# Summing the squares behind the even mixer's output rows on VectorE, with one matmul per sub-tile for the mean

**Profiler page.** One profiled execution on the slowest core, in us unless ns is written; L12 is line 12 of the kernel. 1 busy time (PEld: TensorE's weight loads), 2 busy tenths in 40 slices (PEclk: granted clock), 3 DMA queues, 4 the chain that ended last, 5 costly groups with the idle time before them and its releaser, 6 DMA issues.

```text
span 2414.3 us, 42425 instructions; the slowest of 8 cores (2411.5 to 2414.3 us)
## 1 busy us (share of the span) xinstructions
PE 2324.4 (96%) x15519; PEld 1478.1 (61%) x15536; DVE 899.7 (37%) x1810; ACT 628.2 (26%) x1448; POOL 291.0 (12%) x513
## 2 busy tenths in 40 slices
PE   6999999999999997999999999989999999979998
PEld 3555655666666665666656665556666666656665
DVE  3222587522242226222432238762223322362224
ACT  4111154311121114212231114432111211151111
POOL 1001143000100000001000013400000001030000
PEclk9999999999999998999999999999999999989999
DMA  7538432444444442434564534354443544334442
GB/s 166 82 60 139 62 44 42 72 78 75 75 70 80 72 78 45 97 67 77 106 150 68 91 58 72 55 71 71 70 70 54 97 68 72 54 62 80 68 73 75
DMA packets 68408, 184.96 MB, mean 77 GB/s; under 512 B 9616, under 2 KB 18256, under 8 KB 67920
## 3 DMA queue, kind: packets, MB, share of 16 engines
q0 software_dynamic: 53568, 157.34, 40.5%
q1 hardware_dynamic: 14640, 24.90, 3.5%
HBM read 329.58 MB, written 11.99 MB: 141 GB/s over the span
## 4 chain that ended last, share of the span: by engine, by line
PE 85%; DVE 8%; issue 3%; ACT 2%; DMA 1%; DVEq 0%; ACTq 0%; SPq 0%; POOL 0%; POOLq 0%
PE ps_gupair L311 68%; PE ps_bk L311 17%; DVE sb_hT L708 2%; DVE sb_st L807 1%; DVE sb_rp L775 1%; DMA sb_wring<-wgu 1%; DVE sb_xs L882 1%; DMA sb_xs<-xin 0%; DVE sb_reg L833 0%; DVE sb_xs L716 0%; DVEq L281 0%; DVE sb_ovl L757 0%; DVE sb_xs L682 0%; ACT sb_sqr L533 0%; DVE sb_rp L771 0%
## 5 line engine op out<-in xcount | busy, mean ns | idle before, releaser
L311 PE MATMUL ps_gupair<-sb_hT,sb_wring 128*128 128x384 bf16 (+4 forms) x8688 | 1338.9, 317 | 8.7 <-DVE sb_hT L708 4.8
L311 PEld LDWEIGHTS ps_gupair<-sb_hT,sb_wring 128*128 128x128 bf16 x8688 | 852.6, 98 | 490.3 <-issue 21.8
L675 DVE TENSOR_TENSOR sb_ovl<-sb_rp,ps_gupair 128x384 bf16<-128x384 f32 (+4 forms) x528 | 279.2, 529 | 971.6 <-PE ps_gupair L311 967.2
L526 ACT ACTIVATE sb_rp<-ps_gupair 128x384 f32<-128x384 f32 (+4 forms) x528 | 248.2, 470 | 994.3 <-PE ps_gupair L311 994.0
L311 PE MATMUL ps_bk<-sb_ovl,sb_wring 128*128 128x384 bf16 (+4 forms) x2312 | 374.5, 315 | 2.0 <-DVE sb_xs L876 2.0
L311 PE MATMUL ps_gupair<-sb_ovl,sb_wring 128*128 128x384 bf16 (+4 forms) x2312 | 374.4, 315 | 1.1 <-DVE sb_xs L876 0.5
L311 PEld LDWEIGHTS ps_bk<-sb_ovl,sb_wring 128*128 128x128 bf16 x2312 | 226.1, 98 | 127.5 <-issue 3.2
L311 PEld LDWEIGHTS ps_gupair<-sb_ovl,sb_wring 128*128 128x128 bf16 x2312 | 226.1, 98 | 126.3 <-issue 1.7
L910 POOL DMA_DIRECT2D sb_wring<-wgu x176 | 93.6, 533 | 1208.8 <-PE ps_gupair L311 1068.3
L545 ACT ACTIVATE sb_rp<-sb_xs 128x384 f32<-128x384 f32 (+4 forms) x168 | 84.2, 501 | 430.5 <-DVE sb_xs L682 430.3
L708 DVE SCALAR_TENSOR_TENSOR sb_hT<-sb_xs,sb_cst,ps_bk 128x384 bf16<-128x384 f32 (+4 forms) x280 | 148.7, 584 | 28.7 <-ACT ps_bk L555 28.5
(11 more groups left out here) (122 smaller groups left out, 824.3 us busy)
## 6 DMA issues: line engine op xcount, KB each, us to landing
sb_wring<-wgu POOLq DMA_DIRECT2D x176, 512.0 KB, 5.9
sb_wring<-wd POOLq DMA_DIRECT2D x128, 352.0 KB, 5.4
sb_wring<-wmi POOLq DMA_DIRECT2D x46, 256.0 KB, 5.6
sb_wring<-wmo POOLq DMA_DIRECT2D x16, 256.0 KB, 4.5
sb_xs<-xin SPq DMA_DIRECT2D x4, 768.0 KB, 17.7
y_main<-sb_xs SPq DMA_DIRECT2D x8, 384.0 KB, 2.5
sb_xs<-xin SPq DMA_DIRECT2D x4, 400.0 KB, 7.7
sb_xs<-xin SPq DMA_DIRECT2D x1, 1536.0 KB, 6.3
```

Source lines behind the costliest of these rows:

```text
L311: return self.e.matmul(out, lhsT=lhsT, rhs=rhs, start=start, stop=stop)
L526: self.e.activation(out=M.rp[:, sl.i, 0:n], in_=M.bank[ug.i][:, 0:n], func=AF.Silu).then_inc(S.silu.h, S.silu.tick((g.i, f, j, s.idx)))
L675: self.e.tensor_tensor(out=M.aT[:, j, s.c0:s.c1], in0=M.rp[:, sl.i, 0:n], in1=M.bank[uu.i][:, 0:n], op=ALU.mult).then_inc(S.a.h, S.a.tick( ...
```

**Old kernel.**

- Time, median of 3 runs: 2416.18 us (2416.05 to 2417.04)
- Profiled execution, its own time: 2415.87 us
- Its span on the slowest core: 2414.3 us
- TensorE (PE) busy: 2324.4 us, 96%
- VectorE (DVE) busy: 899.7 us, 37%
- ScalarE (ACT) busy: 628.2 us, 26%
- Granted TensorE clock, mean of the cores: 0.989 to 0.990
- Chain that ended last, share of TensorE: 85%

**Reference program.**

```python
def rmsnorm(x, g):
    xf = x.astype(jnp.float32)
    y = xf * lax.rsqrt(jnp.mean(xf * xf, axis=-1, keepdims=True) + RMS_EPS)
    return (y * g.astype(jnp.float32)).astype(x.dtype)
...
for layer in range(DEPTH):
    x = x + 0.5 * swiglu(rmsnorm(x, g[0]), ...)
    h = rmsnorm(x, g[1])
    if layer % 2 == 0:
        ...                                   # attention and short convolution
        mix = jnp.concatenate([att, gate_b * conv], axis=-1) @ mix_w_out[i]
    else:
        ...                                   # pooling mixer
    x = x + mix
    x = x + 0.5 * swiglu(rmsnorm(x, g[2]), ...)
```

**Patch.** The even mixer calls `rows_out` with `presum=True`. The squares then go to `sb_rp`, whose four slots the next FFN also uses for its SiLU results, so the FFN's first use of each slot waits for the last sum of squares.

```diff
@@ def ffn
         self.rps = [Use(i, None) for i in range(4)]
+        if self.part is not None:
+            for u in self.rps:
+                u.rel = S.part, self.part
@@ def mixer
-        self.rows_out(msubs, msubs, (4, 4), lambda m: self.w1024(M.wmo[m]), free, row, add, nxt, nxt.hs)
+        self.rows_out(msubs, msubs, (4, 4), lambda m: self.w1024(M.wmo[m]), free, row, add, nxt, nxt.hs, presum=True)
```

**Effect.** The edit cost 1.5% of the run time.

The changed kernel takes 2453.44 us (median) against 2416.9 us for the kernel before: 1.0151 times as long, 95% interval 1.0135 to 1.0167, or 36.5 us more. The profiled execution took 2451.98 us, its span on the slowest core is 2450.4 us, against 2414.3 us.

A forecast was written before the change was run, and what follows sets the result against it. The prediction took VectorE's program-order chain in the even mixer's output stage as the new limit. With +3.8 and +12 us, written as about +15.5, in the second group and nearly the same in the first, +30 together, it forecast 2446 us, range 2436 to 2454.

The forecast's parts named there:

- VectorE's serial chain: Even mixer's output stage: add, wait for ScalarE's square, second add; about 1.87 us per 384-column row, 1.66 for 320.
- a row's eight matmuls: Even mixer's output rows: about 1.3 us of TensorE, too short to hide VectorE's work, unlike the down projection's 22 matmuls.
- the first part of the stage: Second group, even mixer's output stage: nine rows at a mean of 1.80 instead of 1.38 us, +3.8 us.
- the second part: Second group's last twelve rows, sixteen normalisations and 3.5 us of holdup: about 34 us, 30 against 17.9 before, +12 us.
- The lead: End of the second group's stage: TensorE can get some 4 us ahead into the next FFN.
- the first group should pay nearly the same: First group's output stage: nearly the second group's about +15.5 us, +30 us for both together.
- The prediction's way to the other side: Two banks and next FFN's lead hide the chain, only the matmuls' 6.8 us count: about 2409.5 us; chance of faster 0.04.
- The matmuls taken out: 42 of the 48 matmuls with the ones matrix, at 0.162 us each: 6.8 us of TensorE's time removed.

**Why the prediction was right, and where it was off.**

The time came out 7 us above the forecast of 2446 us, just inside its range.

The main cause. Running in program order, VectorE must wait for ScalarE to square an output row before it may add the next one, and with the added operations this makes a row longer on VectorE than its eight matmuls are on TensorE. In the trace of the changed kernel one row reads: residual add at 1619.48 us, square at 1620.18, add of the square at 1620.81 after 0.77 us of idle, next residual add at 1621.28, so 1.80 us against 1.38 us on the mean before. That this is the cause is shown by a kernel in which only the order was changed: with the same square and add put behind the next row's residual add (the late add), it took 2429.51 us in place of 2453.44, and 24 of the 36.5 us lost came back.

Point by point:

- The prediction said that VectorE's serial chain, at about 1.87 us for a 384-column row, would replace TensorE as the limit. Right: in the changed kernel consecutive 384-column rows come 1.87 us apart (residual adds at 1633.74 and 1635.61 us).
- It said that a row's eight matmuls, about 1.3 us, are too few to hide an add, the wait for the square and a second add. Right, and it takes both the wait and the work: the wait put into the old kernel without the added work took 2425.67 us, 9 us more than before; the added work without the wait in each row, in the kernel with the late add, cost 12.8 us; together they cost 36.5 us, some 15 us more than the sum of the two. Up to 6 us of these 15 belong to the place of the statistics (below), which the kernel with the wait alone left as it was.
- For the second group it forecast +3.8 us in the first part of the stage; from the fourth to the thirteenth residual add the time went from 12.45 to 16.07 us, +3.6 us. For the second part it forecast +12 us; from that add to the third SiLU product of the next FFN's second sub-tile it went from 34.07 us (1610.71 to 1644.78) to 46.11 us (1633.74 to 1679.85), +12.0 us. Its parts hold too: VectorE's last twelve rows with their normalisations, put at about 34 us, took 33.8 (1633.74 to 1667.54). The lead that TensorE was to get into the next FFN, estimated at 4 us, was 2.8 us of matmuls, and 1.1 us more because TensorE need not wait for the last square. (The two terms make 15.8 us, not the 15.5 that the prediction wrote.)
- The term that was off: "the first group should pay nearly the same". It paid 18.6 us, the second 15.4 us. The first part of the stage cost it about as much, +3.7 us for the nine rows (11.91 to 15.65 us). The second part cost it 15.2 us, from 29.93 us (440.53 to 470.46) to 45.09 us (444.83 to 489.92), where the second group lost 12.0 us. About 1.6 us of the difference are TensorE's clock, which the prediction left out: after 3.68 us of idle and eight matmuls the granted clock was 0.50 from about 477.2 to 480.6 us, in the next FFN, where TensorE runs back to back. From the second step of that FFN to the third SiLU product on its second sub-tile the slowest core took 13.97 us (475.95 to 489.92), core 1, whose clock stayed at 1.00 there, 12.37 us (474.84 to 487.21). Another 0.7 us, an estimate, is the lead, as the first group's FFN starts on a sub-tile of 272 columns: 16 matmuls in 2.02 us, against 2.76 us in the second group. The remaining 0.9 us between the groups was not traced. Some 2 us of the difference of the spans lie outside the two stages, 0.8 us of them ahead of the first, where both kernels do the same work; their cause stays open.
- The prediction's way to the other side was that the two PSUM banks and the next FFN's lead hide the chain. They did not, and more room ahead of TensorE does not help: with a third bank for the output rows the kernel took 2452.75 us. The Trainium skill, "Perfetto Trace Analysis", section "Optimization Strategy", says that the same gap repeating on the engine that should be saturated can mean too few buffers. Here gaps of 0.17 to 0.73 us in row after row on TensorE look just like that, and the run decides against it: the engine that frees the banks was itself the limit.
- The statistics, which the change moves one row forward and which hold a square up behind a table load (3.34 us of idle on VectorE where 0.77 is usual), are a lesser part: moved back alone, the kernel took 2447.31 us. Moved back together with the late add it took 2430.44 us, no less than with the late add alone (2429.51 us); but there a square stood behind the statistics again (3.69 us of idle on VectorE), so what their place is worth once the rows no longer wait is not shown.
- The matmuls taken out are worth something once nothing else holds the rows: with the late add the first part of the second group's stage took 11.30 us, less than the 12.45 us of the old kernel. But the second part has 16 normalisations between the rows, and there VectorE of the late-add kernel was busy without a gap for 7 us on end (1626.1 to 1633.1 us). With the added operations cut to 16 columns (most of the sum is then left out) this kernel took 2421.43 us, so some 7 of its 12.8 us are their time (some 1 us of it as a stretch of half clock in the first group's next FFN, which is gone with the short adds). The last 5.4 us stay open: 2.3 us lie in the first group's stage, 0.7 us in the second's, the rest outside the two.

**What to carry to other kernels.**

Copying a scheme from one loop to another copies its chain: squares summed on VectorE are hidden under 22 matmuls a row, where VectorE waits 1.80 us for TensorE, and cost 36.5 us under 8. Before moving work off the busy engine, add up one iteration on the engine that receives it, waits in program order included, and set that against the iteration of the engine that gives it away. If it does not fit, put the dependent operation behind the next iteration's independent one first; the order alone was worth 24 us here.

**What the runs showed of the hardware.**

- A hand-over between ScalarE and VectorE costs little beside the operations: in the changed kernel a square that started at 1620.18 and took 0.52 us was followed by the dependent add at 1620.81, 0.11 us later; the add before it ended at 1620.03, 0.15 us before the square. The 0.77 us of idle in a row is mostly the square itself.
- TensorE's clock fell after idle time, and the cost depended on which engine set the pace. In the second group's stage, after 2.51 us of idle and eight matmuls, the granted clock went to 0.50 at about 1651.4 us and stayed there through 3.14 us of idle. The next eight matmuls of 320 columns took 2.34 us where they take 1.25 us at the full 2.4 GHz, so about the 1.2 GHz level. It cost next to nothing there: VectorE came to the row behind them at 1659.19 us straight from its normalisations, without waiting for TensorE. Over the whole stretch the granted clock was 0.92 in the first group and 0.95 in the second, in place of 1.00. In the first group the half rate also fell into the next FFN, where TensorE is the limit (0.50 from about 477.2 to 480.6 us, after 3.68 us of idle and eight matmuls), and cost about 1.6 us: 13.97 us on the slowest core, 12.37 us on core 1, whose clock had fallen among the last rows instead (about 467.5 to 471 us) and was back at 1.00. The Trainium skill, "TensorE: Matmul & The Clock Gate", section "HAM oscillation — how this bites in real kernels", treats such half-rate stretches as a cost of idle gaps; the first group's trace agrees, and the second group's shows the gap and the half rate without the cost, because another engine was the limit.
